# Convolution that reads PSUM directly, in a two-layer hybrid diffusion step

**Trace summary.** The page is one execution under the profiler, slowest core; times in us unless marked ns, Lnnn a source line. Parts: engine busy times, 40 slices in busy tenths (PEclk is TensorE's granted clock), DMA queues, the critical chain, the costliest instruction groups (busy, mean ns, idle before and its releaser), DMA issues. The chain is left out here.

```text
span 4842.5 us, 62927 instructions
## 1 busy us (share of the span) xinstructions
PE 4115.0 (85%) x20824; PEld 3449.0 (71%) x20824; DVE 2865.8 (59%) x5634; ACT 1511.8 (31%) x2994; POOL 1772.6 (37%) x1392
## 2 busy tenths in 40 slices
PE   6888788788879959999878887887888799599998
PEld 4566577677668857888645765776776788588886
DVE  4113458455258996678942134584552589966788
ACT  4333433232331112224443344332323311122244
POOL 2244154343432403344432542543334324034443
PEclk8999998899989999999989999988999899999999
DMA  5333231000326928999753332210003279199997
GB/s 190 114 114 114 96 106 62 5 5 1 135 83 249 341 90 303 360 360 363 294 176 109 131 106 100 96 60 5 5 1 135 89 269 337 71 333 355 356 370 281
DMA packets 335074, 819.38 MB, mean 169 GB/s; under 512 B 29548, under 2 KB 109500, under 8 KB 332732
## 3 DMA queue, kind: packets, MB, share of 16 engines
q1 hardware_dynamic: 258772, 530.74, 31.0%
q0 software_dynamic: 73728, 268.47, 14.8%
q10 hardware_dynamic: 2304, 16.78, 0.8%
HBM read 791.15 MB, written 24.74 MB: 168 GB/s over the span
## 5 line engine op out<-in xcount | busy, mean ns | idle before, releaser
L298 POOL TENSOR_TENSOR weight_ring_low<-weight_ring,weights_high 128x512 fp32r<-128x512 f32 x608 | 825.2, 1364 | 1325.4 <-ACT weights_high L270 1324.7
L2033 PE MATMUL bank<-work,weight_ring 128*128 128x256 f32 x4096 | 905.1, 379 | 1.6 <-ACT gates_z L2130 1.6
L2033 PEld LDWEIGHTS bank<-work,weight_ring 128*128 128x128 f32 x4096 | 777.9, 190 | 110.5 <-issue 1.9
L270 ACT ACTIVATE weights_high<-weight_ring 128x512 fp32r<-128x512 f32 x672 | 414.5, 630 | 794.2 <-PE bank L323 539.0
L1448 PE MATMUL bank<-weight_ring 128*128 128x128 f32 x2880 | 393.6, 294 | 54.7 <-ACT weight_ring L1535 23.6
L322 PE MATMUL bank<-weights_high,h_features_high 128*128 128x512 f32 x960 | 387.7, 404 | 57.2 <-POOL weight_ring_low L298 35.5
L1448 PEld LDWEIGHTS bank<-weight_ring 128*128 128x128 f32 x2880 | 367.9, 206 | 91.9 <-ACT weight_ring L1531 36.1
L2049 PE MATMUL bank<-expert_low,expert_gates_split 128*128 128x512 f32 x1024 | 401.4, 392 | 0.0
L323 PE MATMUL bank<-weights_high,h_features_low 128*128 128x512 f32 x960 | 382.5, 398 | 0.0
L326 PE MATMUL bank<-weight_ring_low,h_features_high 128*128 128x512 f32 x960 | 382.0, 398 | 0.0
L1421 POOL TENSOR_TENSOR weight_ring<-weight_ring,layer_tables 128x512 f32<-128x512 f32 x168 | 215.2, 1300 | 377.6 <-DVEq L1644 202.2
(11 more groups left out here) (397 smaller groups left out, 8165.9 us busy)
## 6 DMA issues: line engine op xcount, KB each, us to landing
weight_ring<-in_peer_u_columns_dram SPq DMA_DIRECT2D x256, 512.0 KB, 6.2
weight_ring<-in_peer_v_dram SPq DMA_DIRECT2D x256, 512.0 KB, 5.9
weight_ring<-in_w_in_dram SPq DMA_DIRECT2D x208, 512.0 KB, 5.4
weight_ring<-in_w_mod_dram SPq DMA_DIRECT2D x32, 1024.0 KB, 5.2
weight_ring<-in_w_branch_dram SPq DMA_DIRECT2D x48, 512.0 KB, 6.9
weight_ring<-in_w_mod_dram SPq DMA_DIRECT2D x32, 512.0 KB, 6.6
weight_ring<-in_peer_wq_dram SPq DMA_DIRECT2D x32, 512.0 KB, 5.5
merged<-gate_matrix_rest SPq DMA_DIRECT2D x32, 512.0 KB, 8.8
```

What stands on the lines that cost most here:

```text
L270: nc.scalar.activation(WH[:, k % HIGHS, :], RW[:, j, k, :], ACT.Copy).then_inc(s["high"], 1)
L298: ops.tensor_tensor(RWL[:, j, k, :], RW[:, j, k, :], WH[:, k % HIGHS, :].bitcast(F32), ALU.subtract)\
L2033: mm = nc.tensor.matmul(PS[4 + p % 2][:, b * DENSE:(b + 1) * DENSE], UR[:, q % RB, k * P:(k + 1) * P], HTF[:, k, :], start=(k == 0), stop= ...
```

**Starting point.**

| what | value |
|---|---|
| time, median of 3 runs (lowest, highest) | 4849.85 us (4847.77, 4850.95) |
| the profiled execution: its own time, its span | 4844.33 us, 4842.5 us |
| busy shares of the span | PE 85%, DVE 59%, POOL 37%, ACT 31% |
| mean granted clock of TensorE | 0.934 |
| first layer: first copy of chunks 0 to 5 starts at (us) | 669.37, 686.61, 705.91, 732.13, 755.85, 777.54 |
| taps 2 to 7 on VectorE (L1216), both layers | 288 instructions, 255.7 us, 606 / 618 / 1734 ns (min / median / max) |
| TensorE's longest waits in 660 to 960 us that end in the stage | 14.0 us in 6 waits for GpSimd's remainders, 3.3 us in one wait for the last copy |

**Computes.**

```python
def centred_dwconv(x, w):
    pad = (w.shape[0] - 1) // 2
    return lax.conv_general_dilated(x, w[:, None, :].astype(x.dtype), window_strides=(1,),
                                    padding=[(pad, pad)], dimension_numbers=('NWC', 'WIO', 'NWC'),
                                    feature_group_count=x.shape[-1])
...
    proj = h @ lw['w_in']
...
    g_qkv = jax.nn.silu(centred_dwconv(g_qkv, lw['gdn_conv']))
    g_q, g_k, g_v = jnp.split(g_qkv, [G_HEADS * G_DK, 2 * G_HEADS * G_DK], axis=-1)
```

**Modification.** Blocks are no longer copied to SBUF. VectorE reads each block in its PSUM bank: the middle tap first, over all 384 tokens, which writes `CB`; then the six other taps, each in two instructions, one for the prompt stretch and one for the latent stretch, cut short by up to three tokens at an end. So the zero padding, the memset and the copies go, `CB` has 384 columns, and SiLU is one instruction for a block in place of two. The bank of a block is given back by VectorE behind the taps, where ScalarE gave it back behind the copy, and the z projection waits on the convolution. VectorE's loop over pairs of chunks is unrolled.

```diff
@@ -1101,10 +1096,9 @@
         def stage_gdn_project(l):
 
             s = signals(STREAM + "abhigh ablow"
-                        " banks_free done taps tapcopy filled conv silu zdone zfree"
-                           " abload abdone chain pads cbfree")
-            XC = UP[:, 0:8 * XC_W].rearrange("p (b n) -> p b n", b=8)
-            CB = UP[:, 3200:3200 + 8 * CV_W].rearrange("p (b n) -> p b n", b=8)
+                        " banks_free done taps tapcopy conv silu zdone abload abdone chain")
+            CB = UP[:, 3200:3200 + 8 * TOK].rearrange("p (b n) -> p b n", b=8)
+            SEGMENTS = ((0, SEQ), (SEQ, TOK))
             WC = UP[:, 6400:6656]
             WABH, WABL = WABS[:, 0], WABS[:, 1]
             rows = TAP_ROWS
@@ -1134,10 +1128,10 @@
                         for j in range(2):
                             pe.wait_ge(s["banks_free"], 8 * i + 4 * j + 4)
                             pe_chunk_features(pe, s, 4 * j, i, j)
-                    pe.wait_ge(s["filled"], 4 * chunks)
                     pe_project(pe, s, ((HTH, HTL), (HTH, HTL)), zchunks, chunks,
-                               lambda i, j: (s["zfree"], 2 * i + j + 1), s["zdone"])
+                               lambda i, j: (s["conv"], 4 * chunks - 4 + 2 * j), s["zdone"])
                     pe.wait_ge(s["ablow"], 1)
+                    pe.wait_ge(s["conv"], 4 * chunks)
                     for t in range(TILES):
                         out, rows_t = PS[6][:, t * 32:(t + 1) * 32], slice(t * P, (t + 1) * P)
                         for k in range(KT):
@@ -1148,9 +1142,7 @@
 
                 @block.scalar
                 def _(act):
-                    act.sem_inc(s["banks_free"], 8)
                     act.sem_inc(s["silu"], 8)
-                    act.sem_inc(s["zfree"], 2)
                     act.wait_ge(s["taps"], 1)
                     nc.scalar.activation(WC[:, 0:rows], PS[7][:, 0:rows], ACT.Copy).then_inc(s["tapcopy"], 1)
                     nc.scalar.activation(WABH, WAB, ACT.Copy).then_inc(s["abhigh"], 1)
@@ -1159,21 +1151,9 @@
                         for b in range(4):
                             blk, n = 4 * chunk + b, 4 * (chunk % 2) + b
                             act.wait_ge(s["conv"], blk + 1)
-                            nc.scalar.activation(YC[:, blk, 0:SEQ], CB[:, n, 0:SEQ], ACT.Silu)
-                            nc.scalar.activation(YC[:, blk, SEQ:TOK], CB[:, n, CV_S:CV_S + DEC_SEQ], ACT.Silu)\
-                                .then_inc(s["silu"], 1)
+                            nc.scalar.activation(YC[:, blk, :], CB[:, n, :], ACT.Silu).then_inc(s["silu"], 1)
 
                     def use(i, j):
-                        if i + j == 0:
-                            act.wait_ge(s["pads"], 1)
-                        for b in range(4):
-                            n = 4 * j + b
-                            act.wait_ge(s["done"], 8 * i + n + 1)
-                            act.wait_ge(s["cbfree"], 8 * i + n + 1)
-                            nc.scalar.activation(XC[:, n, XC_P:XC_P + SEQ], PS[n][:, 0:SEQ], ACT.Copy)
-                            nc.scalar.activation(XC[:, n, XC_S:XC_S + DEC_SEQ], PS[n][:, SEQ:TOK], ACT.Copy)\
-                                .then_inc(s["filled"], 1)
-                            act.drain().then_inc(s["banks_free"], 1)
                         if i + j > 0:
                             silu(2 * i + j - 1)
 
@@ -1185,7 +1165,6 @@
                         for t in range(TILES):
                             act.wait_ge(s["zdone"], 6 * i + 3 * j + t + 1)
                             nc.scalar.activation(Z[:, t, ds(2 * CHUNK * i + j * CHUNK, CHUNK)], PS[3 * j + t], ACT.Silu)
-                        act.drain().then_inc(s["zfree"], 1)
 
                     act_split(act, s, chunks, zchunks, use_z)
                     act.wait_ge(s["abdone"], 1)
@@ -1194,31 +1173,29 @@
                 @block.vector
                 def _(dve):
                     clear_last_stage(dve, s)
-                    dve.sem_inc(s["cbfree"], 8)
-                    nc.vector.memset(XC, 0.0).then_inc(s["pads"], 1)
+                    dve.sem_inc(s["banks_free"], 8)
                     c = Chain(dve, s["chain"])
                     dve.wait_ge(s["tapcopy"], 1)
-                    with dve.Fori(0, chunks // 2) as i:
-                        c.enter(i, 8 * CONV_K)
-                        for pair in range(4):
-                            blocks = (2 * pair, 2 * pair + 1)
-                            dve.wait_ge(s["filled"], 8 * i + blocks[1] + 1)
-
-                            dve.wait_ge(s["silu"], 8 * i + blocks[1] + 1)
-                            for tap in range(CONV_K):
-                                for n in blocks:
-                                    w = WC[:, ds(8 * i + n + tap * QBLK, 1)]
-                                    x = XC[:, n, tap:tap + CV_W]
-                                    if tap == 0:
-                                        c.mark(nc.vector.tensor_scalar(CB[:, n, :], x, w, None, ALU.mult))
-                                    else:
-                                        c.sync(but=1)
-                                        c.mark(nc.vector.scalar_tensor_tensor(CB[:, n, :], x, w, CB[:, n, :],
-                                                                              ALU.mult, ALU.add))
+                    side = [tap for tap in range(CONV_K) if tap != PAD]
+                    for chunk in range(chunks):
+                        for pair in range(2):
+                            at = 4 * chunk + 2 * pair
+                            dve.wait_ge(s["done"], at + 2)
+                            dve.wait_ge(s["silu"], at + 2)
+                            for tap in [PAD] + side:
+                                for n in range(2):
+                                    slot, w = (at + n) % 8, WC[:, at + n + tap * QBLK:at + n + tap * QBLK + 1]
+                                    if tap == PAD:
+                                        c.mark(nc.vector.tensor_scalar(CB[:, slot, :], PS[slot][:, 0:TOK], w, None, ALU.mult))
+                                        continue
+                                    for first, last in SEGMENTS:
+                                        lo, hi = max(first, first + PAD - tap), min(last, last + PAD - tap)
+                                        y, x = CB[:, slot, lo:hi], PS[slot][:, lo + tap - PAD:hi + tap - PAD]
+                                        c.sync(but=1 if tap == side[0] else 3)
+                                        c.mark(nc.vector.scalar_tensor_tensor(y, x, w, y, ALU.mult, ALU.add))
                             c.sync()
                             dve.sem_inc(s["conv"], 2)
-                            dve.sem_inc(s["cbfree"], 2)
-                        c.leave(chunks // 2)
+                            dve.sem_inc(s["banks_free"], 2)
 
         GLG = SM[:, 0:48].rearrange("p (t n) -> p t n", t=TILES)
         BTA = SM[:, 48:96].rearrange("p (t n) -> p t n", t=TILES)
```

More of the change, by code:

```diff
@@ L49 @@
 PAD = CONV_K // 2
[L50 to L54, removed]
 QBLK = G_QKV // P
```

**Effect.** New time over old: 0.9908, so faster.

The changed kernel takes 4804.83 us (median of 4 runs, 4803.88 to 4806.40) against 4849.86 us before (4 runs, 4847.77 to 4850.95): a ratio of 0.9908, 95% interval 0.9891 to 0.9925, or 45 us less. The profiled execution took 4803.88 us, its span is 4802.0 us (before 4844.33 and 4842.5).

The account below looks back on a forecast made before the run. VectorE's convolution was taken to pace the gated-delta projection; z would start 16 us earlier, at 669.5 + 5 x 18.9 = 764, about 33 us over two layers, giving 4818 us, range 4796 to 4843.

Parts of the forecast that it names:

- The main cause: Gated-delta projection: VectorE's convolution paces the stage; twelve taps take 6.58 us undisturbed, 13.69 beside GpSimd; taps reading PSUM stay undisturbed.
- additions elsewhere in the kernel: Additions reading a PSUM bank keep 686 ns, from SBUF alone average 1051; so taps reading PSUM were expected undisturbed.
- The strongest way to slower: Taps still write and read SBUF sums; stretched by GpSimd, a chunk takes 27.6 us, the kernel ends at 4904 us.
- What the change adds: Each tap becomes two instructions, 0.26 + 0.40 us; a block takes 4.5 us, a chunk 18.9.
- ends: In the convolution, the part counted beyond the blocks of 4.5 us each in a chunk of 18.9 us; no separate size given.
- The copies: Copies, memset and dynamic tap addresses vanish; on the path they are 1.4 us, from first copy to first tap.
- an earlier start of the z projection: z waits for five convolved chunks and would begin at 764, 16 us earlier; two layers, about 33 us.
- the 1.4 us from the first copy to the first tap: At the start of the convolution, the path share of the vanishing copies, memset and dynamic tap addresses: 1.4 us.
- the z matmuls behind it stay: In the z projection, the matmuls behind its earlier start were claimed to stay as they were.

**Why the prediction was right, and where its size was off.**

**The main cause was named.** VectorE's convolution paces this stage, before and after. Before, each side tap (every tap but the one that starts a block's sum) read two tensors in SBUF, and a tap that met GpSimd's subtraction of the weights' remainders was held up: for the same 390 columns 606 ns at the least, 1734 at the most. After, one of the two inputs lies in PSUM, and no side tap, of at most 255 columns, takes over 486 ns. A chunk of convolution went from about 23.5 to 18.4 us, and the stage from 187.0 to 165 us in each of the two layers: 44 us in the traces, where the medians of the two kernels differ by 45 and the spans of the traced executions by 40.5.

Three runs show that this is the cause. With the copies made again and the taps still reading PSUM the kernel took 4809.27 us; with the same instructions reading the copies in SBUF it took 4886.60, 77 us more. And the kernel before, with GpSimd writing zeros in place of its subtraction, took 4804.90 us, where unaltered it took 4845.21 on that chip; with the zeros every side tap stayed at 605 to 627 ns.

The forecast drew this from additions elsewhere in the kernel: 686 ns with an input in PSUM, 1051 with both in SBUF. The Trainium skill has the rule behind it, in "SBUF — State Buffer", section "Who interferes with whom": a VectorE instruction with two SBUF inputs contends with a GpSimd instruction that reads SBUF, not with one that only writes it, and one with at most one SBUF input, outside the two-port modes, does not contend. All three clauses agree with the runs here: 606 to 1734 ns, 605 to 627 beside the memset, 326 to 486 from PSUM.

**The strongest way to slower did not come about.** It said that taps would still be stretched because their sums lie in SBUF, and put the kernel at 4904 us then. They do, but a tap with this one SBUF input was not held up: the 576 side taps of the changed kernel, and the 576 of the one with the copies made again but not read, reach 488 ns at most.

**What the change adds was sized well.** Splitting each tap in two was put at 18.9 us for a chunk; it measured 18.4. About 1 us of the forecast's chunk, its "ends", came from no row; the measured gap is 0.32 us for every two blocks. The split is a true cost: undisturbed, 24 short taps take 7.83 us where 12 padded ones take 6.5, and with copies and both inputs in SBUF the split kernel was 41 us slower than the kernel before. Reading PSUM pays for that and more.

**The copies were rightly held to matter little.** Made again alone, they lengthened the stages by 1.3 to 3.6 us. With the old copies in place and GpSimd writing zeros the stages took 166 us, against 165 in the changed kernel.

**The size was off: 33 us forecast, 45 measured, within the range.** In the traces the gain is 22 us for each layer; the forecast had 16.4, all of it from an earlier start of the z projection. That term was mis-sized: reckoned from the start of the stage, z came 21.1 us earlier (112.9 us into it, where it was 134.0), 4.7 more than forecast. About 2.3 of these are five chunks at 18.4 in place of 18.9 (92.2 us against 94.5). About 2.1 are the way to the first convolution (20.97 us into the stage, where it was 24.4), which the forecast had shortened only by the 1.4 us from the first copy to the first tap. It had put at nothing that the first copy itself started late. TensorE's last product for the second block ended at 667.9, but ScalarE, which works in one order, first rounded a tile of the next weights at 668.83 and copied only at 669.37:

```profile
667.59 0.33 PE L343 MATMUL bank<-h_features_high,weight_ring_low 128*128 128x384 f32 x1
```

```profile
668.83 0.63 ACT L270 ACTIVATE weights_high<-weight_ring 128x512 fp32r<-128x512 f32 x1 [1.39 <-PE bank L340]
```

VectorE, which reads the bank itself, now starts 0.1 us behind that product, and so saves 1.3 us beyond the copies. And "the z matmuls behind it stay" was not quite so: z took 34.0 us where it took 36.5. Before, TensorE stood 3.3 us ahead of z, and of the first z matmuls those at the lower clock level, 1.2 GHz, took 0.63 us where they take 0.39 later at 2.4 GHz; the granted clock is 0.95 over z. Now TensorE stands 1.4 us and z runs at 1.00 throughout. Against that, the small projection of a and b with the way into the next stage takes 18.0 us, where it took 16.5, at a granted clock of 0.62 in place of 0.69, a mean over the two levels. The stretches of chunk 0, the other chunks up to z, z, and a and b give 2.2 + 18.9 + 2.5 - 1.5 = 22 us for each layer.

**A faster convolution would now gain little.** In the long stretch of the changed kernel TensorE is busy for 85.8 us of 92.2 and VectorE for 88.9. With GpSimd writing zeros in the kernel before, where TensorE paces, a chunk took 17.3 to 17.7 us; so we estimate that at most about 1 us of each 18.4 is left for VectorE to give.

**What to carry to other kernels.**

Where VectorE and GpSimd work side by side, look at the minimum and the maximum of VectorE's instructions of one shape with two SBUF inputs. Here a wide spread (606 to 1734 ns) on the engine that paced the stage was time lost to GpSimd, and either an input left in PSUM or a GpSimd that only wrote took it away. It can be worth more instructions than it saves: here the number of side taps doubled (288 to 576), and the stage still went from 187 to 165 us. Here a bank that is kept until the convolution is done cost TensorE little (four waits, 4.7 us in the first layer), as the banks' next use lies two chunks ahead.

**What the runs showed of the hardware that was not expected.**

- Taps that follow each other without a gap can keep GpSimd out. In the split kernel with taps from SBUF, a remainder that began at 703.64 us, in the middle of 24 taps that took their undisturbed 7.94 us, lasted 5.1 us in place of 1.29, to 0.8 us beyond the start of the next group (707.92); the longest of that stage lasted 5.43. In the next 24 taps, 14.18 us long, it was VectorE that lost. No run shows what decides between the two.
- The first tap, a multiplication with a single SBUF tensor input, is held up even by a GpSimd that only writes. In the kernel before with GpSimd's memset it took, for 390 columns, 404 ns at the least and 816 at the most, where the taps behind it, with two inputs, took 627 at most. In that trace, both layers together, the twelve pairs of first taps without a memset beside them took 0.76 us each, and the twelve with one beside them 1.05 to 1.16. That fits the exception for two-port modes in the same section of "SBUF — State Buffer" in the Trainium skill; that the multiplication runs in such a mode no run shows directly, but two of 384 columns take 0.75 us from SBUF when undisturbed and 1.14 from PSUM.
